# Branch gates computed beside the branches instead of inside a chunked recurrence

**Trace summary.** How to read it: one execution, slowest core, us unless ns; L and a number is a source line. 1 busy time by engine, 2 the same in 40 slices (tenths; PEclk the granted TensorE clock), 3 DMA queues, 4 the chain that set the end, 5 groups by cost and what they waited for, 6 DMA issues and landing times. The chain is left out here.

```text
span 1849.9 us, 31106 instructions
## 1 busy us (share of the span) xinstructions
PE 1586.2 (86%) x13104; PEld 1081.0 (58%) x13105; DVE 880.1 (48%) x1000; ACT 568.8 (31%) x847; POOL 190.5 (10%) x133
## 2 busy tenths in 40 slices
PE   2799799797799999999979999973999999999910
PEld 1674444343567676776734434542888888888810
DVE  5437335556312232212206425545668557666648
ACT  1201032222112111121210001222668657766532
POOL 0007000111000000000003201110000100101035
PEclk9999899899899999999989999975999999999965
DMA  9544210100911101010042421225579668785563
GB/s 330 196 157 159 102 46 23 68 11 23 281 46 43 42 30 47 25 48 30 31 161 102 170 70 57 80 80 208 215 262 368 245 232 280 259 301 200 186 237 127
DMA packets 101160, 258.08 MB, mean 140 GB/s; under 512 B 6080, under 2 KB 24128, under 8 KB 97984
## 3 DMA queue, kind: packets, MB, share of 16 engines
q1 hardware_dynamic: 86976, 207.50, 31.8%
q10 hardware_dynamic: 7888, 26.48, 3.8%
q0 software_dynamic: 6192, 22.55, 3.3%
HBM read 208.80 MB, written 47.71 MB: 139 GB/s over the span
## 5 line engine op out<-in xcount | busy, mean ns | idle before, releaser
L935 PE MATMUL ps<-hT,ring 128*128 128x512 f32 x512 | 224.0, 595 | 0.0
L555 PE MATMUL ps<-hT,ring 128*128 128x512 f32 x448 | 197.2, 599 | 10.3 <-PEq L131 10.3
L935 PEld LDWEIGHTS ps<-hT,ring 128*128 128x128 f32 x512 | 96.0, 190 | 115.9 <-issue 114.8
L555 PEld LDWEIGHTS ps<-hT,ring 128*128 128x128 f32 x448 | 85.8, 193 | 120.5 <-issue 120.5
L798 ACT ACTIVATE gst<-ps 128x512 f32<-128x512 f32 x32 | 19.1, 597 | 247.2 <-PE ps L935 247.2
L897 DVE TENSOR_TENSOR m_S<-ps,pc 128x256 f32<-128x256 f32 x16 | 6.8, 424 | 162.1 <-PE ps L917 162.1
L1647 DVE TENSOR_TENSOR wg_lo<-wg,wg_hi 128x2048 fp32r<-128x2048 f32 x32 | 73.3, 2293 | 15.2 <-ACT wg_hi L1616 10.7
L1605 ACT ACTIVATE xT<-ps,modc 128x128 f32<-128x128 f32 x208 | 75.8, 480 | 3.6 <-PE ps L1706 3.6
L1616 ACT CAST wg_hi<-wg 128x2048 fp32r<-128x2048 f32 x32 | 59.4, 1906 | 41.5 <-PEq L1516 29.5
L1647 DVE TENSOR_TENSOR wu_lo<-wu,wu_hi 128x2048 fp32r<-128x2048 f32 x32 | 71.8, 2284 | 0.6 <-ACT wu_hi L1616 0.6
L1647 DVE TENSOR_TENSOR wd_lo<-wd,wd_hi 128x2048 fp32r<-128x2048 f32 x32 | 71.8, 2282 | 0.0
(11 more groups left out here) (327 smaller groups left out, 3205.1 us busy)
## 6 DMA issues: line engine op xcount, KB each, us to landing
wg<-e_gate_dram SPq DMA_DIRECT2D x16, 2048.0 KB, 11.6
wu<-e_up_dram SPq DMA_DIRECT2D x16, 2048.0 KB, 9.6
wd<-e_down_dram SPq DMA_DIRECT2D x16, 2048.0 KB, 11.5
mod_w<-w_mod_dram SPq DMA_DIRECT2D x24, 1024.0 KB, 5.2
ys_scratch<-yst ACTq DMA_DIRECT2D x25, 512.0 KB, 6.8
ring<-w_in_dram SPq DMA_DIRECT2D x10, 1024.0 KB, 6.3
ys_scratch<-nought SPq DMA_DIRECT2D x1, 8704.0 KB, 38.7
ring<-w_in_dram SPq DMA_DIRECT2D x16, 512.0 KB, 4.2
```

What stands on the lines that cost most here:

```text
L555: ins = pe.matmul(bank(m % 4), ring[:, n // 2 % 3, n % 2, kc, :], hT[:, kc, h * 512:(h + 1) * 512], start=(kc == 0), stop=(kc == KC - 1))
L935: ins = pe.matmul(bank(6 + h), ring[:, 0, g % 2, kc, :], hT[:, kc, h * 512:(h + 1) * 512], start=(kc == 0), stop=(kc == KC - 1))
```

**Old kernel.**

| | us |
|---|---|
| median of 3 runs | 1853.28 (1852.59 to 1855.51) |
| the profiled execution | 1852.0, span 1849.9 |
| TensorE busy in the span | 1586.2 (86%) |
| VectorE busy | 880.1 (48%) |
| ScalarE busy | 568.8 (31%) |
| recurrence, from its first gate to its last product | 479 to 951 |
| branch stage | 952 to 1098 |
| output projection and normalisations | 1098 to 1250 |

**Reference program.**

```python
h = _ln(x) * (1 + scale1) + shift1
z = h @ w_in                                   # z_gate: the last 2 * 1024 columns
y_a = rwkv7_branch(z_rwkv, ...)                # 8 heads x 64, a state update per token
y_b = spatial_gating_branch(z_sg, ...)
gate_a = jax.nn.sigmoid(z_gate[..., :D_MODEL])
gate_b = jax.nn.sigmoid(z_gate[..., D_MODEL:])
mixed = (gate_a * (y_a @ w_branch_a) + gate_b * (y_b @ w_branch_b)) @ w_out
x = layer_norm(alpha * x + (1 + gate1) * mixed, ln1_g, ln1_b)
...                                            # router and experts
```

**Modification.** The gates leave the recurrence, and `gates_scratch` in DRAM is gone. In the recurrence the transposes and products of the next pair are issued between the levels of `inverse` and the steps of `state`, in banks 6 and 7. In the branch stage each of 16 steps computes one gate chunk from `hT` and one branch chunk. Both are done in three passes: each f32 operand is split into a rounded part (`hi`, a cast on ScalarE) and the rest (`lo`, a subtraction on VectorE), and hi x hi, lo x hi and hi x lo are summed. The normalisation of the recurrence's output runs over the first steps with single buffers. The output projection is a function of its own, which loads `w_out` in 8 pieces at its start.

```diff
@@ run_recurrence @@
-            def gate(g):
-                pe.wait_ge(gw[g % 2], 16 * (g // 2 + 1))
-                for h in range(2):
-                    need(pe, gate_sig=2 * g - 1 + h)
-                    for kc in range(KC):
-                        ins = pe.matmul(bank(6 + h), ring[:, 0, g % 2, kc, :], hT[:, kc, h * 512:(h + 1) * 512], start=(kc == 0), stop=(kc == KC - 1))
-                    ins.then_inc(S["gate_mm"], 1)
...
                 for n, off in enumerate((o8, o16, o32)):
+                    if more:
+                        turn_vb(j + 1, n) if n < 2 else turn_x(j + 1)
                     for q in EVEN_ODD:
...
             for j in range(NJ):
-                gate(2 * j)
-                inverse(j)
-                gate(2 * j + 1)
                 more = j + 1 < NJ
                 nothing = lambda: None
...
+                inverse(j, more)
                 if more:
-                    products(j + 1)
+                    b_products(j + 1, 0)
+                state(j, 0, [lambda: b_products(j + 1, 1), lambda: turn_k(j + 1)] if more else [nothing] * 2)
+                state(j, 1, [lambda: k_products(j + 1, 0), lambda: k_products(j + 1, 1)] if more else [nothing] * 2)
@@ mix_branches, ScalarE @@
+            def weights(n):
+                q = n % 2
+                act.wait_ge(g_in[q], 16 * (n // 2 + 1))
+                need(act, gate_mm=n - 1)
+                act.copy(g_hi[:, q], graw[:, q]).then_inc(S["g_hi"], 1)
...
+            weights(0)
+            for kc in range(KC):
+                act.copy(h_hi[:, kc, :], hT[:, kc, :]).then_inc(S["h_hi"], 1)
...
+                if 1 <= n <= NP:
+                    need(act, var_mm=n)
+                    act.activation(sq, banks(2), ACT.Sqrt, bias=eps[:]).then_inc(S["sd"], 1)
+                for h in range(2):
+                    need(act, gate_mm=n + 1, prod=2 * n - 1 + h)
+                    act.activation(sg[:, h, :], bank(4 + h), ACT.Sigmoid).then_inc(S["sig"], 1)
@@ mix_branches, VectorE @@
+                if 1 <= n <= NP:
+                    normalise(n - 1)
+                    if n < NP:
+                        centre(n)
+                j = n % KC
+                for h in range(2):
+                    need(dve, sig=2 * n + h + 1, br_mm=n + 1)
+                    if n < KC:
+                        need(dve, y_lo=NP, y_hi=NP, ya=NP if n >= NP else 0)
+                        dve.tensor_tensor(mixed[:, j, H[h]], bank(6 + h), sg[:, h, :], ALU.mult).then_inc(S["prod"], 1)
...
@@ mix_branches, TensorE @@
+            def split_product(b, w, x, chunks, here, done):
+
+                for kc in range(chunks):
+                    here(kc)
+                    for h in range(2):
+                        for m, (i, o) in enumerate(((0, 0), (1, 0), (0, 1))):
+                            ins = pe.matmul(bank(b + h), w[i][:, kc, :], x[o][:, kc, H[h]], start=(kc == 0 and m == 0), stop=(kc == chunks - 1 and m == 2))
                 ins.then_inc(S[done], 1)
...
+            means(0, rt[:, 0, :], "mean_mm")
+            for n in range(N2):
+                q = n % 2
+                need(pe, g_hi=n + 1, g_lo=n + 1, sig=2 * n)
+                split_product(4, (g_hi[:, q], g_lo[:, q]), (h_hi, h_lo), KC, lambda kc: need(pe, h_hi=kc + 1, h_lo=kc + 1) if n == 0 else None, "gate_mm")
+                need(pe, b_hi=n + 1, b_lo=n + 1, prod=2 * n)
+                more = NP if n >= KC else 0
+                split_product(6, (b_hi[:, q], b_lo[:, q]), (y_hi, y_lo), NP, lambda kc: need(pe, y_hi=more + kc + 1, y_lo=more + kc + 1) if n % KC == 0 else None, "br_mm")
+                if n < NP:
+                    need(pe, sq=n + 1)
+                    means(2, sq, "var_mm")
+                    if n + 1 < NP:
+                        need(pe, yc=n + 1)
+                        means(0, rt[:, n + 1, :], "mean_mm")
@@ project_out @@
+            for kc in range(KC):
+                sp.dma_start(wo[:, kc, :], a["w_out"][kc * P:(kc + 1) * P, :]).then_inc(wo_in[kc], 16)
```

More of the change, by code:

```diff
@@ L183, in build @@
                     phase_ends()
+                mix = mix_weights(env)
                 with ExitStack() as s:
[L185 to L189, removed]
+                    run_recurrence(tiles(s), env, mix, ys_d)
+                    phase_ends(keep=[n for n in sems if n.startswith("x_")])
+            kept.close()
+            h_lo = tiles(through)("hT_lo", [P, KC, T], F32R)
+            with ExitStack() as d:
+                mixed = tiles(d)("mixed", [P, KC, T])
+                with ExitStack() as s:
+                    mix_branches(tiles(s), env, mix, mixed, h_lo, g_d, bonus_d, yb_d)
+                    phase_ends()
+                x1b = tiles(d)("x1b", [P, NT // 2, D])
                 x1 = [rt[:, i, :] if i < NT // 2 else x1b[:, i - NT // 2, :] for i in range(NT)]
-                mix_branches(tiles(s), env, x1, x1_d, logits, g_d, bonus_d, yb_d, gates_d, n2_d)
-                phase_ends()
+                with ExitStack() as s:
+                    project_out(tiles(s), env, mixed, x1, x1_d, logits, n2_d)
+                    phase_ends()
             through.close()
@@ L764, in _ @@
         def _(sp):
[L765 to L772, removed]
+            for n in range(2):
+                mix["load_gate"](sp, n)
+                mix["load_branch"](sp, n)
             sp.wait_ge(nought_ready, 1)
@@ L792, in _, with inverse @@
         def _(act):
[L793 to L798, removed]
             def turned_vb(j, q):
                 need(act, vb_mm=2 * j + q + 1)
-                act.copy(VB[:, j % 2, q], whole(q)).then_inc(S["VB"], 1)
+                act.copy(VB[:, j % 2, q], whole(6 + q)).then_inc(S["VB"], 1)
             def raw_x(j):
-                need(act, x0_mm=j + 1, offs=j)
-                act.copy(xraw[:], whole(2)).then_inc(S["xraw"], 1)
+                need(act, x0_mm=j + 1, offs=3 * j, X=j)
+                act.copy(xraw[:], whole(6)).then_inc(S["xraw"], 1)
             def turned_k(j):
                 need(act, kt_mm=j + 1)
-                act.copy(KT[:, j % 2], whole(3)).then_inc(S["KT"], 1)
-            def inverse(j):
+                act.copy(KT[:, j % 2], whole(7)).then_inc(S["KT"], 1)
+            def inverse(j, more):
                 for q in EVEN_ODD:
@@ L822, in inverse, with state @@
                         act.copy(Tt[:, q], half(2 * q, 0)).then_inc(S["T"], 1)
-            def state(j, q, between):
+            def state(j, q, more):
                 c, b = 2 * j + q, 4 + q
@@ L827, in state @@
                 act.copy(U0[:], half(b, 0)).then_inc(S["U0"], 1)
-                between[0]()
                 need(act, u_mm=c + 1)
                 act.copy(U[:], half(b, 1)).then_inc(S["U"], 1)
-                between[1]()
+                if more and q == 0:
+                    turned_k(j + 1)
                 need(act, y_mm=c + 1)
@@ L839, in _ @@
             for j in range(NJ):
-                sigmoids(2 * j)
-                inverse(j)
-                sigmoids(2 * j + 1)
                 more = j + 1 < NJ
-                nothing = lambda: None
-                state(j, 0, [lambda: turned_vb(j + 1, 0), lambda: turned_vb(j + 1, 1)] if more else [nothing] * 2)
-                state(j, 1, [lambda: raw_x(j + 1), lambda: turned_k(j + 1)] if more else [nothing] * 2)
+                inverse(j, more)
+                for q in EVEN_ODD:
+                    state(j, q, more)
         @block.vector
@@ L855, in first_x, with first_masks, first_r, second_masks @@
                     .then_inc(S["X"], 1)
[L857 to L871, removed]
+            def first_masks(j, q):
+                need(dve, yrb_mm=2 * j + q + 1, y_mm=2 * j - 2)
+                dve.tensor_tensor(YRB[:, j % 2, q], whole(7 - q), two_masks("y8_upinc"), ALU.mult).then_inc(S["YRB"], 1)
+            def first_r(j, q):
+                need(dve, YRB=2 * j + q + 1, u_mm=2 * j - 2 + q + 1)
+                dve.tensor_tensor(R[:, q], YRB[:, j % 2, q, 0], one_mask("ident", NP), ALU.add).then_inc(S["R1"], 1)
+            def second_masks(j, q):
+                need(dve, akrk_mm=2 * j + q + 1, y_mm=2 * j - 2)
+                dve.tensor_tensor(AKRK[:, j % 2, q], whole(6 + q), two_masks("up_upinc"), ALU.mult).then_inc(S["AKRK"], 1)
+            def off_diagonal(j, n):
+                need(dve, xraw=j + 1, tz_mm=level(j - 1, n, 1))
+                name, o = (("o8", o8), ("o16", o16), ("o32", o32))[n]
+                dve.tensor_tensor(o[:].rearrange("p a q n -> p (a q) n"), xraw[:].rearrange("p a q n -> p (a q) n"), one_mask(name, 2 * NP), ALU.mult) \
+                    .then_inc(S["offs"], 1)
             def add_to_r(q, b, h, done):
@@ L899, in _ @@
             first_x(0)
-            products(0)
+            for q in EVEN_ODD:
+                first_masks(0, q)
+                first_r(0, q)
+            for q in EVEN_ODD:
+                second_masks(0, q)
+            off_diagonal(0, 0)
             for j in range(NJ):
+                more = j + 1 < NJ
```

(208 more changed lines are left out.)

126 lines of the change are left out of this document (24 added, 102 removed).

**Effect.** New time over old: 0.965, so faster.

The kernel takes 1787.82 us (median of 4 runs, 1786.72 to 1790.31) against 1852.93 us before: a ratio of 0.965, 95% interval 0.963 to 0.967, or 65 us less. The profiled run took 1790.31 us, with a span of 1788.6 us.

What follows compares the result with a forecast made beforehand. TensorE was taken to bound the recurrence and the branch stage. 1853 - 228 (recurrence) + 157 (branch stage) + 5 (output weights) = 1787 us, range 1766 to 1818.

Steps and rivals of the forecast that it cites:

- What bounds the kernel: Recurrence and branch stage: TensorE sets the time, busy 459 of 472 us and 129 of 146 us.
- The recurrence, 228 us less: Recurrence: without its 16 gates it would take 244 us instead of 472, 228 less.
- the gates hid few waits: Recurrence: of the 248 us left without gates, almost all is TensorE's own work, about 29 of 31 us a pair.
- the gain hoped for from the new order: Recurrence: the next pair's turns and products between dependent steps would help bring the 248 us left to 244.
- the 224 taken off: Recurrence: 16 gates in f32 at 14.0 us each, 224 us removed.
- The branch stage and the output's wait, 162 us more: Branch stage about 303 us against 146, 157 more; output stage about 5 us more for weights no longer found loaded.
- 0.233 from the expert stage's rows: Branch stage: each 128x512 pass on split operands takes 0.233 us, three 0.70 us, against 0.875 us in f32.
- The 5 us for the output's weights: Output stage: it no longer finds its weights loaded, about 5 us more.
- The 10 us put down for waits on the normalisation: Branch stage: waits for the normalisation chain, with one buffer each instead of two, cost 10 us.
- The way to slower: Recurrence: without 128x512 products the granted clock falls, 422 us instead of 244, kernel about 1965 us; slower given 0.08.

**Why the prediction was right, and where two of its terms were not.**

The main cause of the 65 us is the arithmetic, and not the new place of the gates. A gate or branch product of 128x512 costs TensorE 0.858 us in f32 and 0.680 us as three passes on split operands, and there are 384 of them, 256 in the gates and 128 in the branches. With all of the change but one f32 product in the place of three passes the kernel took 1844.7 us, 7 us under the kernel before (1852.1), while the full change took 1787.8. And with only the gates' passes brought into the kernel before, the gates left inside the recurrence, it was 43 us ahead when its experts began. All else that the change does, the freed recurrence and the missing round trip through DRAM among it, comes to 7 us, net of what a fill of zeros, told below, took back.

**What bounds the kernel: right.** The forecast said that TensorE sets the time in the recurrence and in the branch stage, so that work moved between them moves little but its own time. In the recurrence the pairs of chunks are, but for the first, about as long as before without their gates. The last copy of a pair, on ScalarE's timeline, comes every 30.5 us in the kernel after:

```profile
521.03 0.37 ACT L819 COPY rt<-ps 128x256 f32<-128x256 f32 x1 [3.36 <-PE ps L917]
...
551.69 0.37 ACT L819 COPY rt<-ps 128x256 f32<-128x256 f32 x1 [3.36 <-PE ps L917]
...
582.14 0.37 ACT L819 COPY rt<-ps 128x256 f32<-128x256 f32 x1 [3.36 <-PE ps L917]
```

Before, it came 58.75 us after the last one (538.99 to 597.74), with two gates that took 13.93 us each from their start to the next product: 30.9 us without them. In these pairs the gates had hidden no waits.

**The recurrence, 228 us less: off by 13.5 us.** It became 214.5 us shorter. The step that failed is "the gates hid few waits": true of the dependencies in the chain, but the gates had also hidden something that is no dependency. The first pair took 52.3 us. Before, it took 69.6 us with 28 us of gates, so 41.6 without. Of the 10.7 us more, 3.7 are no loss: the second pair's eight groups of products now stand ahead of the first pair's last copy, and stood behind it before (538.75 to 542.5). The rest is waits in "issue", for nothing that the profile shows, 8.3 us against 4.9 before, and stretches at half the clock behind two of them, about 3 us by the distance of their groups (0.86 us instead of 0.47), all while 8.7 MB of zeros go to DRAM, as they do in the kernel before. With that fill moved into the branch stage the recurrence took 256.5 us instead of 268.35 and the kernel 1776.8 us, 11 us less than with the change alone; with it moved to the third pair the first took 41.3 us, and the waits moved to the third. So the fill costs the kernel after 11 us and cost the kernel before at least its 4.9 us of waits: about 6 of the 13.5 us are new cost beside the fill.

Another 4 are the gain hoped for from the new order, which did not come in: pairs two to seven took 30.4 to 33.3 us. And 16 gates are 222.9 us at 13.93 us each, 1 us less than the 224 taken off. The last 2 us no run settles; four short waits in "issue" in the fifth pair, 1.9 us together, stand where the kernel before has none.

**The branch stage and the output's wait, 162 us more: off by 7 us the other way.** They measured 155 us. A pass takes 0.227 us where the forecast had 0.233 from the expert stage's rows, which over 1152 passes is the 7 us. The 5 us for the output's weights were about right: TensorE waits 8.4 us for `w_out` at the start of the output stage, where it stood 4.1 us before. The 10 us put down for waits on the normalisation are there: 7.5 us, with a slow clock behind the longest of them. In the third step TensorE stands 4.7 us until the square is made, and the next eight records take 5.7 us instead of 3.1 (in the step before, 779.59 to 782.73). The chain on the other engines in the kernel after (SPq is the queue that issues the loads):

```profile
776.27 0.33 SPq L1083 DMA_DIRECT2D mixed<-g_scratch  x1
...
777.24 0.33 SPq L1045 DMA_DIRECT2D ring<-w_in_dram  x1
...
783.40 1.05 ACT L1100 CAST g_hi<-ring 128x1024 fp32r<-128x1024 f32 x1 [8.48 <-DMA ring<-w_in_dram]
...
786.28 1.11 ACT L1121 ACTIVATE mixed<-ps,eps 128x1024 f32<-128x1024 f32 x1
787.43 6.55 DVE L1158 RECIPROCAL mixed<-mixed 128x1024 f32<-128x1024 f32 x1 [1.12 <-ACT mixed L1121]
...
796.16 2.39 POOL L1132 TENSOR_TENSOR mixed<-mixed 128x1024 f32<-128x1024 f32 x1 [16.63 <-DVE mixed L1160]
798.63 2.36 POOL L1134 TENSOR_TENSOR rt<-mixed 128x1024 f32<-128x1024 f32 x1
...
801.02 0.33 SPq L1083 DMA_DIRECT2D mixed<-g_scratch  x1
...
801.10 1.22 DVE L1154 TENSOR_TENSOR mixed<-rt,ps 128x1024 f32<-128x1024 f32 x1 [5.01 <-POOL rt L1134]
...
802.39 1.89 POOL L1130 TENSOR_TENSOR mixed<-mixed 128x1024 f32<-128x1024 f32 x1 [1.40 <-DVE mixed L1154]
...
804.34 3.78 PE L1197 MATMUL ps<-mixed,consts 128*128 128x512 f32 x4 [4.69 <-POOL mixed L1130]
```

From the reciprocal to the square it is 16.9 us, longer than the 16.3 us (72 passes) of a step, and with one buffer each the next of the four 128-channel parts can't start ahead. The chain also starts late. The root at 786.28 stands on ScalarE behind the cast of the next gate weights, which waits 8.48 us for its load, and that load (777.24) is issued behind the wait for the last product of the part before, on GpSimd. So the loads are part of a ring that comes round every 24.8 us (776.27 to 801.02), where TensorE's own work of such a step is 19.8 us (72 passes and 8 records of the means). What the load's place in the queue costs by itself no run shows. With f32 products in the place of the passes, whose step is 20.6 us, and 24.0 with the means, TensorE never waited for the square.

So the predicted 1787 us meets the measured 1787.8 better than its terms do, and that is luck: 13.5 us too much saving in one stage and 7 us too much cost in the other, together 59.5 us by the traces, and the rest is 1.7 us in the other stages and the difference between the profiled runs (61.3 us apart) and the medians (65.1 us).

**The way to slower: did not happen.** The forecast's rival was that the granted clock falls to its lower level (1.2 GHz) for want of 128x512 products. It was 1.00 from 521 to 735 us, seven pairs in which TensorE did nothing but 64x64 products:

```profile
521.00:735.00 214.00, 205.59 (x6688) 200.31 (x6683) 92.85 (x202) 55.72 (x136) 0.00 (x0) 1.00 0.02 4
```

In the first pair, once the first 3 us of the stage were over, the products fell to the pace of the lower level only behind the waits of 2.5 and 2.7 us.

**What to carry to other kernels.**

Price the work by the pace of its records, before and after, and price the move apart from the arithmetic: here the arithmetic was worth 57 us and the move 7. Before a long product is taken out of a stretch of many short instructions, look at what the DMA engines do there: here a stretch of small products fetched its own instructions through them, and a bulk transfer beside it cost TensorE 11 us that no semaphore shows. When steps get faster, look again at every side chain that fitted into one of them, above all with a single buffer or with a load queued behind its end.

**What the runs showed of the hardware.**

A stretch of 64x64 products is held up by a bulk DMA that it doesn't depend on. The DMA queues of the kernel after over the recurrence (packets, MB, share of the 16 engines) show the queue for instructions:

```profile
q1 hardware_dynamic: 18768, 10.49, 13.4%
q8 instruction: 63, 1.03, 1.6%
```

That is 16.4 KB a packet, one every 4.2 us, and 252 records of TensorE a packet (7936 products and 7934 weight loads in 63 packets). While the 8.7 MB fill ran, TensorE waited 8.3 us in four pieces of 1.4 to 2.7 us for nothing that the profile shows; a fill two pairs later brought four waits of 1.4 to 3.2 us there, and none was left over 0.4 us in the recurrence once the fill was gone from it. The waits also stand one packet's worth of instructions apart: from each of the four to the next TensorE's timeline counts 126 products, which with their weight loads are 252 records. That the cause is a late instruction packet is inferred from this, since no row ties a packet to a wait, and why the packet is late no run shows. The Trainium skill, "Runtime: NRT & Kernel Launch", section "Instruction fetch mechanics", says that the sequencer fetches 16 KiB blocks over a DMA queue of its own and that the cost of crossing a block is mostly hidden. The size of the packets agrees. That the cost is hidden holds in the pairs without bulk traffic, but for short waits such as four of 0.3 to 0.55 us in the fifth pair, again 126 products apart; with the fill running it did not hold, and the measurement decides.

The kernel before had the same fill in the same place and showed two waits of over 1 us in its first pair, 2.6 and 1.8 us, and no fall of the clock behind them: there 28 us of that pair were gates, 16 products each in 14 us, where the 64x64 products fill the same time with hundreds.
